# High part of the next tile's weights at the head of each all-token step, each convolution's SiLU ahead of the following tile's evacuation

### What is the reference?

```python
h = rmsnorm(x, norm_mix_pre)
proj = h @ w_in                       # float32, 1024 -> about 13,000 columns
hq, hf, hi, hog, sz, sxbc, sdt, xq, gate_logits = split(proj)
# HGRN2: the forget gate is wanted for every token that a core's tokens see
f = lb + (1 - lb) * sigmoid(hf); g = log(f); b = cumsum(g) in chunks; exp(b) ...
# Mamba-2: causal depthwise convolution of 4 taps, then SiLU, for every token
xbc = silu(conv(sxbc) + conv_b)
# cross-attention, three gated branches, output projection, SwiGLU: own tokens only
```

### What was edited?

In ScalarE's program, the high parts are now made in one place only: at the head of each all-token step, for the next all-token tile. The calls behind the evacuation and in the own-token steps go. The SiLU of the tile before now stands ahead of this tile's evacuation. The tiles S0, S1 and S2 keep their high parts in the norm stage.

```diff
 HI_RING, RAW_RING = 3, 13
-AHEAD = 6
...
             def all_tokens(kind, s):
                 n, use = FIRST_SLAB[kind, s], A_USE[kind, s]
-                hi_parts(n + 1, n - 1)
+                hi_parts(SPLIT[min(ORDER[n] + 1, len(SPLIT) - 1)], n - 1)
+                if kind == "S" and s and ("csilu", s - 1) not in STEPS:
+                    conv_silu(s - 1)
                 b = bank[use % 2]
                 act.wait_ge(sem("slab_used"), n + 1)
...
                 ins.then_inc(sem("a_evac"), 1)
-                hi_parts(n + AHEAD, n)
-                if kind == "S" and s and ("csilu", s - 1) not in STEPS:
-                    conv_silu(s - 1)
...
             def own_tokens(kind, c):
                 n = LAST_SLAB[kind, c]
-                hi_parts(n + 1, FIRST_SLAB[kind, c] - 1)
                 if kind == "C":
...
-                    hi_parts(n + AHEAD, n)
                     return
...
-                hi_parts(n + AHEAD, n)
```

### Where does the old version spend its time?

One profiled execution on the slowest core, in us unless ns is written; L12 is line 12 of the kernel. 1 busy time (PEld: TensorE's weight loads), 2 busy tenths in 40 slices (PEclk: granted clock), 3 DMA queues, 4 the chain that ended last, 5 costly groups with the idle time before them and its releaser, 6 DMA issues.

```text
span 510.5 us, 6999 instructions; the slowest of 8 cores (506.6 to 510.5 us)
## 1 busy us (share of the span) xinstructions
PE 487.3 (95%) x2560; PEld 305.2 (60%) x2560; DVE 275.3 (54%) x500; ACT 217.3 (43%) x374; POOL 79.5 (16%) x53
## 2 busy tenths in 40 slices
PE   6899999999999999999999999999999999999983
PEld 3486556666666576587764665656868853333331
DVE  2765578557873552986447737585650135533312
ACT  3724465324322823773223235964745422432311
POOL 2032111222311130420301322113000000000000
PEclk9899999999999999999999999999999999999998
DMA  7997677865558764262889995999799989999993
GB/s 179 337 337 262 197 236 219 253 238 197 190 184 292 243 207 168 82 204 63 273 255 280 330 312 182 281 343 343 265 301 322 346 267 294 327 339 338 306 332 125
DMA packets 39730, 130.78 MB, mean 256 GB/s; under 512 B 4305, under 2 KB 8657, under 8 KB 39442
## 3 DMA queue, kind: packets, MB, share of 16 engines
q1 hardware_dynamic: 35008, 125.36, 75.6%
q10 hardware_dynamic: 4690, 4.99, 3.2%
HBM read 130.07 MB, written 0.26 MB: 255 GB/s over the span
## 4 chain that ended last, share of the span: by engine, by line
PE 84%; DMA 6%; DVE 4%; ACT 3%; issue 1%; SPq 0%; DVEq 0%; ACTq 0%
PE bank L616 33%; PE bank L705 33%; DMA raw<-in_stream 4%; PE bank L629 4%; DMA h_tok<-in_x 2%; PE bank L713 2%; PE bank L820 2%; PE bank L841 2%; PE bank L875 1%; PE bank L858 1%; PE bank L831 1%; PE bank L834 1%; PE bank L843 1%; PE bank L781 1%; DVE cv L1307 1%
## 5 line engine op out<-in xcount | busy, mean ns | idle before, releaser
L584 POOL TENSOR_TENSOR w_lo<-raw,w_hi 128x1024 fp32r<-128x1024 f32 x31 | 76.6, 2473 | 272.9 <-ACT w_hi L916 272.9
L616 PE MATMUL bank<-h_hi,w_hi 128*128 128x512 f32 (+1 forms) x264 | 105.2, 398 | 1.4 <-issue 1.4
L616 PE MATMUL bank<-h_hi,w_lo 128*128 128x512 f32 (+1 forms) x264 | 101.4, 384 | 0.0
L616 PE MATMUL bank<-h_lo,w_hi 128*128 128x512 f32 (+1 forms) x264 | 101.4, 384 | 0.0
L984 ACT ACTIVATE btmp<-bank 64x512 f32<-64x512 f32 (+1 forms) x52 | 29.9, 583 | 117.7 <-PE bank L705 117.1
L705 PE MATMUL bank<-raw,own_st 128*64 128x512 f32 (+1 forms) x288 | 74.1, 603 | 0.0
L1307 DVE SCALAR_TENSOR_TENSOR cv<-xpad,cols,cv 128x512 f32<-128x512 f32 x72 | 68.1, 945 | 2.5
L616 PEld LDWEIGHTS bank<-h_hi,w_hi 128*128 128x128 f32 x264 | 49.6, 188 | 27.9 <-issue 17.8
L616 PEld LDWEIGHTS bank<-h_hi,w_lo 128*128 128x128 f32 x264 | 49.6, 188 | 10.1
L616 PEld LDWEIGHTS bank<-h_lo,w_hi 128*128 128x128 f32 x264 | 49.7, 188 | 9.3 <-issue 0.5
L1305 DVE TENSOR_SCALAR cv<-xpad,cols 128x512 f32<-128x512 f32 x24 | 15.3, 639 | 68.3 <-ACT xpad L948 63.0
(11 more groups left out here) (268 smaller groups left out, 563.5 us busy)
## 6 DMA issues: line engine op xcount, KB each, us to landing
raw<-in_stream SPq DMA_DIRECT2D x234, 512.0 KB, 10.5
h_tok<-in_x SPq DMA_DIRECT2D x4, 512.0 KB, 9.7
xt<-in_x ACTq DMA_DIRECT2D x4, 512.0 KB, 8.4
memT<-in_memT ACTq DMA_DIRECT2D x1, 1024.0 KB, 10.4
mem<-in_mem ACTq DMA_DIRECT2D x1, 1024.0 KB, 8.2
q_tok<-in_x_own ACTq DMA_DIRECT2D x1, 256.0 KB, 8.9
zg<-in_post ACTq DMA_DIRECT2D x1, 256.0 KB, 10.7
zg<-in_fpost ACTq DMA_DIRECT2D x1, 256.0 KB, 9.4
```

The lines of the kernel that those rows point to most:

```text
L584: g.tensor_tensor(w_lo[SLOT[n]][:], raw[SLOT[n]][:], w_hi[ORDER[n] % HI_RING][:].bitcast(F32), ALU.subtract).then_inc(sem("lo_pool"), 1)
L616: last = mm(bank[use % 2][:, c], l[:, w], rr[:, k, c], start=k == 0 and j == 0, stop=k == KT - 1 and j == 2)
```

### How fast was the old version?

| | |
|---|---|
| time, median of 3 runs | 510.88 us (510.4 to 511.1) |
| the profiled execution's own time | 512.54 us |
| span of its slowest core, shown here | 510.5 us (the 8 cores: 506.6 to 510.5) |
| TensorE (PE) busy | 487.3 us, 95% |
| VectorE (DVE) busy | 275.3 us, 54% |
| ScalarE (ACT) busy | 217.3 us, 43% |
| GpSimd (POOL) busy | 79.5 us, 16% |
| read from HBM | 130.07 MB, 255 GB/s over the span |

### What did the forecast say?

TensorE was taken to bound the kernel from 26 to 400 us, the weight stream following the slots it frees. The sum was 510.9 + 13.6 (f tiles' lateness) - 0.5 (conv gain) = 524.0 us, range 517 to 529 us.

### Did it help?

Run time went up by 2.6%.

The changed kernel took 524.21 us (median of 4 runs, 523.3 to 526.78) against 510.99 us before (510.4 to 511.18): 2.63% slower, ratio 1.0263 with a 95% interval of 1.0243 to 1.0283. The difference is 13.2 us.

A forecast was written before the change was run, and what follows sets the result against it.

The forecast's parts named there:

- ScalarE reaches the heads of the f steps late: Gate stage: ScalarE, full of logs, exponentials and table loads, makes f3's parts ready at 326.2 us, 5.2 us late.
- f5 starts 7.3 us late in all, f7 13.6: TensorE's f tiles: f5 starts at 351.0 instead of 343.68 us, f7 at 374.9 instead of 361.31.
- The head of f6 moves by the same 7.3 us: ScalarE's program: the head of step f6 moves from 364.0 to 371.3 us, by f5's whole lateness.
- The gain of the conv stage: The 24 conv tiles: ScalarE gets there in time, and 0.5 us is gained.
- GpSimd's subtraction leaves the convolution's time: Conv stage: the low part's subtraction no longer runs during the convolution; given as the reason for the 0.5 us gain.
- The lateness goes through to the end: Behind f7: the weight stream pauses until slots come free, so the 13.6 us reach the kernel's end.
- the rival: Weight stream, about saturated from 424 us, runs ahead in TensorE's stalls; 13.6 us vanish, 510 us; faster 0.04, same 0.03.

### Why was the prediction right: the time, its direction and its main term, with smaller terms missed?

The main cause of the slowdown: the high parts of the tiles f3, f5 and f7 are now made only at the head of the step before, and ScalarE, full of the gate's work, reaches that place late. The three waits of TensorE for the weights' two parts ahead of the tiles f3, f5 and f7, and the slow clock behind them, cost 16.3 us (the stretch from the start of f2 to the end of f7 took 72.05 us in place of 55.78); the conv stage gave 2.65 us back. With the f tiles' high parts alone made late, the same stretch took 72.8 us; with only the conv steps changed it took 55.8 us, as before. All stage times here are of core 5.

- **"ScalarE reaches the heads of the f steps late": right.** The forecast followed ScalarE's program to the heads of steps f2, f4 and f6, where it now makes the high parts of f3, f5 and f7, and added 3.6 us for the two parts (high part by ScalarE, low part by GpSimd). After the change f3 started 14.96 us behind f2, and 15.1 us had been forecast. The wait moved the start of f3 by 5.1 us; 5.2 had been forecast.
- **"f5 starts 7.3 us late in all, f7 13.6": nearly right, in another make-up.** The waits proper were 5.08, 2.22 and 4.12 us, 11.4 in all. With the slow tiles between them f5 was 8.8 us late and f7 14.6 us late, counted from f2. With TensorE kept at full clock by matmuls put into the waits, f5 was 7.4 us late, as the forecast had it without a term for the clock, but f7 only 11.5 us.
- **"The head of f6 moves by the same 7.3 us": too much.** It took all of f5's lateness through to ScalarE's next work. But in the kernel before, a subtraction of GpSimd ran beside VectorE's operation on f5 for which ScalarE waits: it took 2.62 us, and 0.54 us where the subtraction had gone. That gives 2.1 us back, so that with TensorE at full clock the head of f6 came 5.2 us late and not 7.3. It also took 2.62 us with only the conv steps changed, and 0.54 us with only the f tiles' parts made late. In the changed kernel itself the head came 8.3 us late, as the slow matmuls of f3 and f5 are in it.
- **The clock: a term that was missing.** The sum took every tile at its old 5.7 us. Behind each wait the granted clock over the tile was 0.77 to 0.79, and f3, f5 and f7 took 7.3 us. The full-speed spacing of 0.23 us between matmuls is the 2.4 GHz level; with 0.43 us between them, as at the start of f3, the clock is near half of it, the 1.2 GHz level. That is 1.5 to 1.7 us for each tile, 4.9 us in all: 1.54 and 1.60 between the tiles and 1.71 in f7. The loss differs from core to core: behind the wait of 5.0 us it was 1.5 to 2.8 us, behind that of 4.0 us 1.7 to 2.5 us, and behind that of 2.8 us 1.6 us on three cores and nothing on five; in all 3.9 to 5.7 us. With matmuls put into the waits, all three tiles went back to 5.7 us at a clock of 1.00. The Trainium skill names these two levels in "TensorE: Matmul & The Clock Gate", section "What's actually happening", and ties them to how busy the array has been; the trace agrees.
- **The gain of the conv stage: right in sign, too small.** 0.5 us had been put, and 2.65 us were measured. 1.0 us of it is the SiLU: moved alone, it made the stretch from S2 to f2 1.0 us shorter, 0.8 of that between S21 and S22. There the SiLU had stood behind ScalarE's evacuation of S21, and TensorE waited 0.8 us for it ahead of the transposes of the convolution. About 1.6 us are left for the parts. S22 to S23 fell from 15.24 to 14.30 us: TensorE had waited 0.86 us for S23's low part, which was made from 277.62 to 279.96 us with the tile starting at 280.06; after the change it was ready 10 us ahead of the tile (263.15 + 2.40 against 275.52). S17 to S18 fell by 0.5 us, as the next point explains, and S4 to S5 by 0.3 us. (Neither S22 to S23 nor these two fell with the SiLU moved alone.)
- **"GpSimd's subtraction leaves the convolution's time": right.** The multiply-adds of the convolution fell from a mean of 945 to 752 ns, 14.0 us of VectorE's time. In the convolution of S16 three of them had taken 4.35 us with a subtraction at 204.79 to 207.40 us beside them, and 2.33 us with none; there TensorE did wait for what VectorE makes next, by 1.1 us before (the product of `Xt` and `CBT` at 211.52 us), and no longer. With the SiLU moved alone the mean stayed at 946 ns, and with SiLU and conv parts moved it was 752 ns, so it is the subtraction's place. "SBUF — State Buffer", section "SBUF: two separate sides", in the Trainium skill says that a VectorE instruction with two SBUF inputs and a GpSimd instruction that reads SBUF exclude each other for the whole instruction; the trace agrees. Little of these 14 us reaches the end, as the whole conv stage became only 2.65 us shorter: TensorE mostly doesn't wait for the convolution.
- **"The lateness goes through to the end": right, and the rival fell.** The rival was that the weight stream, nearly saturated in the last 80 us, would run ahead in the stalls and swallow them. It took 134.7 us from the end of f7 to the last landing before and 134.3 after. The stream did run ahead in the first two waits (DMA share 0.98 and 1.02 in them), but the lead ended there: in the third wait the share was 0.40 and in f7, from 371 to 379 us, 0.01, where before it had been 0.96. Most of the time that the DMA queue waited in the changed kernel, it waited for TensorE's products on slabs (188.7 us for the all-token tiles, 153.4 us for the own-token ones). So behind f7 the stream again follows TensorE, and the lead was worth 0.4 us.

The sum, as measured on core 5: waits 11.4, slow clock 4.9, conv stage -2.65, together 13.6 us, against 13.2 us in the medians. (The span of core 5 in the two traces differs by 10.3 us only: its first tiles started 1.9 us earlier and its end came 1.4 us sooner behind f7. Where they start varies by more than 3 us between executions, whatever was changed.) That the forecast of 524.0 us met 524.2 us to 0.2 us is luck: its waits were 2.2 us too long and its conv gain 2.1 us too small, and the two covered most of the 4.9 us of clock that it lacked. What was not luck is the direction, the three places of the waits and their size within 2.2 us in 13.6.

### What carries over to other kernels?

How far ahead a helper's result is made has to be judged at each place where it is wanted, and from the helper's own program: here "at the head of the step before" was early enough for the conv tiles and for five of the eight f tiles, and 2 to 5 us late for three, since ScalarE's program there was full of other work. Write down for each tile when the engine reaches that line, add the durations of what follows, and compare it with the consumer's start.

When a change makes a busy TensorE wait some microseconds, add the slow matmuls behind the wait: here the waits of 4.0 and 5.0 us cost another 1.5 to 2.8 us each, and that of 2.8 us 1.6 us on three of the eight cores.

When a lateness is carried along a chain of engines, ask at each link what else the change takes away there: here a subtraction that no longer stood beside VectorE's work gave 2.1 us back.

### What did the runs show of the hardware that was not expected?

- On core 5 a wait as short as 2.76 us (ahead of f5) was followed by a tile at a granted clock of 0.77, as was the one of 5.0 us, and the loss behind the two was the same, 1.60 and 1.54 us. It need not be so: on five of the eight cores f5 took 5.7 us behind the same wait, at full speed, and there f3 had taken 7.9 to 8.5 us.
- With the conv steps alone changed, on the second chip, the granted clock of core 5 was 0.86 between 225 and 232 us, with TensorE busy in all 7.0 us of it and in 19.4 of the 20 us ahead, at a clock of 1.00. The changed kernel kept 1.00 in the same stretch. So the clock also fell once where no idle time of some microseconds had gone ahead; the runs don't say why.
- A VectorE operation of one 128x512 tile took 2.62 us beside a GpSimd subtraction of 2.35 us, and 0.54 us without it.
